# Attention in 64-row products, the two softmax groups back to back, the output projection first unsplit and then split, and the output in rows of 64

### What is the reference?

```python
# D_MODEL 1024, SEQ 512, 16 heads of 64, 4 key/value heads, D_FF 2816
def swa_mixer(h, w_qkv, q_gain, k_gain, sinks, w_o, rel_bias):
    q, k, v = split(h @ w_qkv)
    q, k = rms_norm(q, q_gain), rms_norm(k, k_gain)          # per head
    scores = einsum('bnqhgd,bnkhd->bnhgqk', q, k) * HEAD_DIM ** -0.5 + bias
    scores = where(valid, scores, -inf)                      # window, and keys before the sequence
    m = maximum(max(scores), sink)
    p = exp(scores - m)
    p = p / (sum(p) + exp(sink - m))
    return einsum('bnhgqk,bnkhd->bnqhgd', p, v) @ w_o

def conv_glu_ffn(h, w_up, conv_w, conv_b, w_down):
    g, val = split(causal_conv3(h @ w_up) + conv_b)
    return (silu(g) * val) @ w_down

h = h + swa_mixer(rms_norm(h, mix_norm[1]), ...)
h = h + conv_glu_ffn(rms_norm(h, ffn_norm[1]), ...)
```

### What was edited?

- Scores: each head is a product of its own over 64 rows and 196 columns, the two heads of a pair on rows 0 to 63 and 64 to 127 and into separate banks. `k_t` and `v_z` lose their zeros and the memsets of them. The one-row mask product goes; VectorE adds the key mask to the bias table (`mask_bias`) in the first down-projection stage.
- Values: each of the two key/value heads is a product of its own into 64 partitions.
- VectorE does the shift of group 1 right behind the normalisation of group 0; ScalarE now places the values. Scores of group 1 start inside the value projection.
- Output projection: the chunks of group 0 are whole, those of group 1 split, and the last four go half by half of the output.
- The gains of the second feed-forward norm are applied as h1 is evicted, and its split goes in pairs of tiles.
- The output goes out as rows 0 to 63 from SyncE and rows 64 to 68 from ScalarE.

```diff
@@ -101,7 +101,7 @@
-S_BANKS = ((0, 2, 3, 6), (4, 5, 7, 1))
+S_BANKS = ((0, 2, 3, 6), (4, 1, 5, 7))
 K_BANKS, VAL_BANKS = (2, 3), (5, 7)
@@ -109,7 +109,7 @@
 WHOLE = frozenset([C_UP1 + 4 * f + WHOLE_I for f in range(PAIRS // 2)] +
-                  [c + 4 + i for c in (C_Q, C_WO) for i in range(4)])
+                  [c + i for c in (C_Q + 4, C_WO) for i in range(4)])
 WO_BANKS = (2, 6)
@@ -181,8 +181,8 @@
         k_stat = sb("k_stat", [P, 3, 2 * KV_HEADS])
-        k_t = sb("k_t", [P, 2, 2, WIN])
-        v_z = sb("v_z", [P, 2, 2, 3, HD])
+        k_t = sb("k_t", [P, 2, 2, WIN])[:, 0]
+        v_z = sb("v_z", [P, 2, 2, 3, HD])[:, :, :, 0:2, :]
         q_s = sb("q_s", [P, D_MODEL])
...
@@ -449,8 +445,8 @@
                 half = slice(j * 512, (j + 1) * 512)
-                sp.dma_start(out[:, half], h1[0:NQ, half]).then_inc(out_stored, 16)
-            sp.wait_ge(out_stored, 16 * 2)
+                sp.dma_start(out[0:STEP, half], h1[0:STEP, half]).then_inc(out_stored, 16)
+            sp.wait_ge(out_stored, 16 * 4)
@@ -581,21 +577,19 @@
             pool.wait_ge(out_free, A_DN0 + KT)
-            for part in (k_t, v_z):
-                pool.memset(part[:], 0.0).then_inc(kv_zeroed, 1)
             pool.dma_start(valid_sb[0:NQ, :], valid).then_inc(valid_landed, 16)
...
             pool.wait_ge(rk_ready, 1)
-            for j in range(2):
-                eight = slice(8 * j, 8 * j + 8)
-                pool.wait_ge(q_mean, j + 1)
-                pool.tensor_tensor(q_stat[0:NQ, 2, eight], q_stat[0:NQ, 1, eight], half_neg[0:NQ, 0:8], ALU.pow)\
+            for n in range(4):
+                four = slice(4 * n, 4 * n + 4)
+                pool.wait_ge(q_mean, n // 2 + 1)
+                pool.tensor_tensor(q_stat[0:NQ, 2, four], q_stat[0:NQ, 1, four], half_neg[0:NQ, 0:4], ALU.pow)\
                     .then_inc(rq_ready, 1)
-            pool.wait_ge(o_full, 3)
-            pool.wait_ge(rq_ready, 2)
+            pool.wait_ge(o_full, 6)
+            pool.wait_ge(rq_ready, 4)
             pool.memset(act_s[:, :, :, 0:2].bitcast(F32), 0.0).then_inc(pads_q, 1)
@@ -747,11 +741,6 @@
             act.wait_ge(gated_lo, GROUPS)
-            act.wait_ge(rows_landed, 16)
-            act.activation(beyond[:].rearrange("p (x n) -> p x n", x=2),
-                           rowp[0:1, PR_KEYS:PR_KEYS + WIN].unsqueeze(1).broadcast_to([1, 2, WIN]), ACT.Copy)\
-                .then_inc(beyond_ready, 1)
-            act.activation(ones_r[:], ones[0:1, 0:NQ], ACT.Copy).then_inc(beyond_ready, 1)
             act.dma_start(bias[0:NQ, :, :],
@@ -811,21 +800,24 @@
             through(C_Q + 3)
-            act.wait_ge(kv_zeroed, 2)
             for t, n in ((0, P), (1, LAST_KEYS)):
...
             queries(0)
-            through(C_WO + 0)
+            through(C_WO + 4)
             act.wait_ge(k_turned, 4)
             act.wait_ge(gains_ready, 2)
-            for x in range(2):
-                part = slice(x * HD, (x + 1) * HD)
-                act.activation(k_t[part, :, x, :], ps[part, 6, 0:2 * WIN].rearrange("p (c n) -> p c n", c=2), ACT.Copy,
-                               scale=qk_gain[part, :]).then_inc(k_placed, 1)
+            act.activation(k_t.rearrange("p c n -> p (c n)"), ps[:, 6, 0:2 * WIN], ACT.Copy,
+                           scale=qk_gain[:]).then_inc(k_placed, 1)
             turned_q(0)
-            through(C_WO + 2)
+            through(C_WO + 6)
+
+            def place_v():
+                act.wait_ge(chunk_used, C_VAL + 2)
+                for t, n in ((0, P), (1, LAST_KEYS)):
+                    values = ps[0:n, VAL_BANKS[t], 0:KV_HEADS * HD].rearrange("p (c x d) -> p c x d", c=2, x=2)
+                    act.activation(v_z[0:n, t], values, ACT.Copy, scale=r_col[0:n, 2, t:t + 1]).then_inc(v_placed_z, 1)
@@ -843,28 +835,32 @@
+            def split_o(half):
+                two = slice(2 * half, 2 * half + 2)
+                act.wait_ge(o_full, 2 * half + 4)
+                act.activation(o_h[:, two, :].rearrange("p k n -> p (k n)"), ps[:, O_BANKS[1 + half], 0:2 * NQ], ACT.Copy)\
+                    .then_inc(o_hi, 1)
+
             exponents(0, 0)
+            queries(1)
             exponents(0, 1)
-            queries(1)
-            through(C_WO + 3)
             turned_q(1)
+            through(C_WO + 7)
+            place_v()
             turned_p(0, 0)
...
             through(C_UP1 + 0)
-            act.wait_ge(o_full, 1)
-            act.activation(o_h[:].rearrange("p k n -> p (k n)"), ps[:, O_BANKS[0], 0:4 * NQ], ACT.Copy)\
-                .then_inc(o_hi, 1)
             exponents(1, 0)
...
             turned_p(1, 0)
-            through(C_UP1 + 1)
             turned_p(1, 1)
+            split_o(0)
+            split_o(1)
             through(C_UP1 + 3)
...
                 act.wait_ge(h1_placed, j + 1)
-                for d in range(4 * j, 4 * j + 4):
-                    act.activation(hn_h[:, d, own], h1_t[:, d, :], ACT.Copy, scale=gain(PC_FFN + KT + d))\
-                        .then_inc(hn_hi, 1)
+                for d in (4 * j, 4 * j + 2):
+                    act.activation(hn_h[:, d:d + 2, own], h1_t[:, d:d + 2, :], ACT.Copy).then_inc(hn_hi, 1)
             for j in range(2):
@@ -900,6 +896,12 @@
+            for j in range(2):
+
+                act.wait_ge(added, j + 1)
+                half = slice(j * 512, (j + 1) * 512)
+                act.dma_start(out[STEP:, half], h1[STEP:NQ, half]).then_inc(out_stored, 16)
+
         @block.vector
@@ -1124,8 +1126,20 @@
+            def mask_bias(n):
+
+                four = slice(4 * n, 4 * n + 4)
+                if n == 0:
+                    dve.wait_ge(bias_landed, 16)
+                    dve.wait_ge(rows_landed, 16)
+                table = bias[0:NQ, four, 0:BACK]
+                dve.tensor_tensor(table, table, rowp[0:NQ, PR_KEYS:PR_KEYS + BACK].unsqueeze(1)
+                                  .broadcast_to([NQ, 4, BACK]), ALU.add).then_inc(bias_masked, 1)
+
             for m in range(KT):
                 advance(ahead_of(C_DN0, PAIRS, m))
+                if 3 <= m < 7:
+                    mask_bias(m - 3)
                 dve.wait_ge(chunk_used, last_chunk(C_DN0, PAIRS, m))
@@ -1176,26 +1190,18 @@
                                   .broadcast_to([n, KV_HEADS, HD]), ALU.mult).then_inc(k_scaled, 1)
-            through(C_VAL + 1)
             means_q(0)
-            through(C_WO + 1)
-
-            def place_v():
-                dve.wait_ge(chunk_used, C_VAL + 2)
-                dve.wait_ge(kv_zeroed, 2)
-                for t, n in tiles:
-                    values = ps[0:n, VAL_BANKS[t], 0:KV_HEADS * HD].rearrange("p (c x d) -> p c x d", c=2, x=2)
-                    dve.tensor_scalar(v_z[0:n, t, :, 0:3:2, :], values, r_col[0:n, 2, t:t + 1], None, ALU.mult)\
-                        .then_inc(v_placed_z, 1)
+            through(C_WO + 4)
             def shift_scores(c, half):
-                dve.wait_ge(rq_ready, c + 1)
+                dve.wait_ge(rq_ready, 2 * c + half + 1)
                 for i in range(4 * half, 4 * half + 4):
                     head = 8 * c + i
-                    dve.wait_ge(s_full, 4 * c + i // 2 + 1)
+                    if i % 4 == 0:
+                        dve.wait_ge(s_full, 8 * c + i + 4)
                     dve.scalar_tensor_tensor(out=s[0:NQ, c, i, :],
-                                             in0=ps[0:NQ, S_BANKS[c][i // 2], i % 2 * WIN:(i % 2 + 1) * WIN],
+                                             in0=ps[0:NQ, S_BANKS[c][i // 4 * 2 + i % 2], i // 2 % 2 * WIN:(i // 2 % 2 + 1) * WIN],
                                              scalar=q_stat[0:NQ, 2, head:head + 1], in1=bias[0:NQ, head, :],
@@ -1230,60 +1236,58 @@
-            def place_o(half):
+            def place_o():
+                dve.wait_ge(o_full, 2)
+                dve.tensor_copy(o_t[:].rearrange("p k n -> p (k n)"), ps[:, O_BANKS[0], 0:4 * NQ]).then_inc(o_placed, 1)
+
+            def split_o(half):
                 two = slice(2 * half, 2 * half + 2)
-                dve.wait_ge(o_full, half + 2)
-                dve.tensor_copy(o_t[:, two, :].rearrange("p k n -> p (k n)"),
-                                ps[:, O_BANKS[1 + half], 0:2 * NQ]).then_inc(o_placed, 1)
-
-            dve.wait_ge(bias_landed, 16)
+                dve.wait_ge(o_hi, half + 1)
+                dve.tensor_tensor(o_l[:, two, :].rearrange("p k n -> p (k n)"), ps[:, O_BANKS[1 + half], 0:2 * NQ],
+                                  o_h[:, two, :].rearrange("p k n -> p (k n)").bitcast(F32), ALU.subtract)\
+                    .then_inc(o_lo, 1)
+
+            dve.wait_ge(bias_masked, HEADS // 4)
             shift_scores(0, 0)
...
             scale_p(0, 0)
+            means_q(1)
             scale_p(0, 1)
-            means_q(1)
-            through(C_WO + 2)
-            place_v()
-            through(C_WO + 3)
+            shift_scores(1, 0)
             turned_p(0, 0)
             turned_p(0, 1)
-            shift_scores(1, 0)
```

(106 more changed lines are left out.)

### What did one profiled run look like?

How to read it: one execution, slowest core, us unless ns; L and a number is a source line. 1 busy time by engine, 2 the same in 40 slices (tenths; PEclk the granted TensorE clock), 3 DMA queues, 4 the chain that set the end, 5 groups by cost and what they waited for, 6 DMA issues and landing times. The chain is left out here.

```text
span 470.9 us, 7914 instructions; the slowest of 8 cores (468.4 to 470.9 us)
## 1 busy us (share of the span) xinstructions
PE 453.8 (96%) x2820; PEld 380.8 (81%) x2820; DVE 383.6 (81%) x648; ACT 308.1 (65%) x539; POOL 201.7 (43%) x219
## 2 busy tenths in 40 slices
PE   7899999998999999999999999999999999999994
PEld 7789999998999999999999999983754454444552
DVE  3677788897577999999999976689885888878993
ACT  5655578765346697878777634448652987767871
POOL 2335306766222133655656531263200287766840
PEclk9999999999999999999999999999999999999998
DMA  7999998663998878667676676673736899999970
GB/s 219 305 297 312 284 277 244 181 180 93 285 309 248 268 241 244 222 217 223 195 239 203 214 235 214 231 232 126 228 129 193 262 325 347 318 331 308 323 275 24
DMA packets 33498, 112.98 MB, mean 240 GB/s; under 512 B 3561, under 2 KB 6169, under 8 KB 33459
## 3 DMA queue, kind: packets, MB, share of 16 engines
q1 hardware_dynamic: 31104, 110.40, 74.2%
q10 hardware_dynamic: 2227, 2.03, 2.1%
q0 software_dynamic: 128, 0.05, 0.1%
HBM read 111.02 MB, written 1.45 MB: 239 GB/s over the span
## 5 line engine op out<-in xcount | busy, mean ns | idle before, releaser
L918 DVE TENSOR_TENSOR w_l<-raw_a,w_h 128x1024 fp32r<-128x1024 f32 x125 | 156.8, 1273 | 21.3 <-ACT w_h L645 21.0
L1342 PE MATMUL ps<-hn_s,w_h 128*128 128x392 f32 x480 | 142.4, 366 | 0.2
L645 ACT ACTIVATE w_h<-raw_a 128x1024 fp32r<-128x1024 f32 x125 | 128.9, 1050 | 8.9 <-DMA raw_a<-stream 6.9
L1343 PE MATMUL ps<-hn_s,w_l 128*128 128x196 f32 x480 | 121.1, 252 | 0.0
L1343 PEld LDWEIGHTS ps<-hn_s,w_l 128*128 128x128 f32 x480 | 91.7, 191 | 0.0
L1342 PE MATMUL ps<-act_s,w_h 128*128 128x392 f32 x304 | 89.2, 365 | 2.4 <-issue 1.4
L1342 PEld LDWEIGHTS ps<-hn_s,w_h 128*128 128x128 f32 x480 | 90.1, 188 | 1.1 <-issue 0.8
L1343 PE MATMUL ps<-act_s,w_l 128*128 128x196 f32 x304 | 76.8, 252 | 0.0
L918 DVE TENSOR_TENSOR w_l<-raw_b,w_h 128x1024 fp32r<-128x1024 f32 x54 | 66.7, 1257 | 12.1 <-ACT w_h L645 12.0
L1342 PEld LDWEIGHTS ps<-act_s,w_h 128*128 128x128 f32 x304 | 57.1, 188 | 3.5 <-issue 1.8
L1343 PEld LDWEIGHTS ps<-act_s,w_l 128*128 128x128 f32 x304 | 58.1, 191 | 0.0
(11 more groups left out here) (198 smaller groups left out, 786.9 us busy)
## 6 DMA issues: line engine op xcount, KB each, us to landing
raw_a<-stream SPq DMA_DIRECT2D x134, 512.0 KB, 6.7
raw_b<-stream SPq DMA_DIRECT2D x64, 512.0 KB, 6.4
mix_w<-ws_t SPq DMA_DIRECT2D x4, 520.0 KB, 8.0
mix_b<-b_s SPq DMA_DIRECT2D x4, 392.0 KB, 8.7
rel_lines<-line_sb ACTq DMA_DIRECT2D x1, 1138.5 KB, 15.5
raw_a<-stream SPq DMA_DIRECT2D x4, 256.0 KB, 7.8
bias<-rel_lines ACTq DMA_DIRECT2D x1, 845.2 KB
first<-x_first SPq DMA_DIRECT2D x1, 544.0 KB, 4.8
```

The costliest lines, as they stand in the source:

```text
L645: act.activation(halves(c)[0], raw(c), ACT.Copy).then_inc(hi_split, 1)
L918: dve.tensor_tensor(halves(c)[1], raw(c), halves(c)[0].bitcast(F32), ALU.subtract)\
L1342: pe.matmul(both, stat_h, mov, start=start, stop=False)
L1343: return pe.matmul(both[:, 0], stat_l, mov_h, start=False, stop=stop)
```

### How fast was the old version?

| | us |
|---|---|
| time, median of 3 runs | 473.07 (472.2 to 473.71) |
| the profiled execution, its own time | 472.92 |
| its span on the slowest core | 470.9 (cores 468.4 to 470.9) |
| TensorE busy | 453.8 (96%) |
| VectorE busy | 383.6 (81%) |
| ScalarE busy | 308.1 (65%) |
| GpSimd busy | 201.7 (43%) |
| DMA | 112.98 MB, mean 240 GB/s |

### What did the forecast say?

The prediction took TensorE work to bound attention, if VectorE's softmax keeps up, and the output transfer to bound the end. It summed 473.1 - 5.5 (attention and h1 gains, net) - 2.0 (output) = 465.6 us, range 462.5 to 469.0.

### What happened to the run time?

The kernel now needs 0.91% more time.

The changed kernel takes 477.43 us (median of 4 runs, 476.55 to 478.47) against 473.39 us before (4 runs, 472.2 to 474.24). The ratio is 1.0091, with a 95% interval of 1.007 to 1.0111: it is slower by 0.9%, where 1.6% faster was forecast. The profiled execution took 478.47 us; its span on the slowest core, core 5, is 476.6 us, and the cores lie between 470.5 and 476.6 us, where those of before lay between 468.4 and 470.9 us. Two of the kernels measured further down also had executions 29 to 51 us longer, with four cores at a granted clock of 0.81 to 0.94; the medians in this document are those of the others.

The account below looks back on a forecast made before the run.

Parts of the forecast that it names:

- a late placement of group 0's output: Attention: VectorE does a maximum and four shifts before placing the first output group, about 1.3 us of TensorE idle.
- three splits ahead of the first h1 addition: Before the first h1 addition: three weight splits come first, a new wait of about 1.7 us.
- attention and the gains of h1: Net saving of about 5.5 us from scores, values and folded gains, less the new waits.
- The forecast's own terms: Saved: scores 5.8, values 2.0, gains folded into h1's eviction 1.0 us; lost: waits of 1.3 and 1.7 us.
- Scores in 64 rows: Attention scores: mask product gone, halves side by side, a pair about 0.4 instead of 1.13 us, 5.8 us less.
- Values in 64 columns: Attention value products: 2.0 us in group 0, about the same in group 1, both halve: 2.0 us less.
- The two forecast waits: TensorE waits for group 0's late output placement, about 1.3 us, and splits before the first h1 addition, about 1.7 us.
- The output in rows of 64: Kernel's end: the output transfer should spread over more DMA engines, taking 2 us off the 4.5 us wait.
- The masking that VectorE took over: Mask work moves into the down-projection before attention, said not to be short of VectorE time.
- should only shift: Second feed-forward stage: expected only to shift, with no saving or loss in the sum.
- The way to the other side: Attention: 64-row products don't overlap, softmax waits and masking eat the mask's 2.6 us, output gains nothing: 475 us; slower 0.03.

### Why was the prediction wrong?

The change made the kernel 0.9% slower (477.43 us against 473.39), and 465.6 us had been forecast.

**The main cause.** ScalarE takes its work in program order. The change makes the last four output-projection chunks the ones that are split (taken apart by ScalarE and VectorE before TensorE multiplies them), and puts the splits of chunks 4 to 6 ahead of the keys' placement and of the exponents of group 0. Their ring buffers are held by query chunks 4 to 6, which aren't split and are free only when TensorE has multiplied them. So ScalarE waited 4.1 us and then 8.5 us for weights that had not landed, and TensorE waited 3.3 us for the keys and 5.4 us for the queries of group 1 (3.7 to 4.4 us on the other cores). After each hole the granted clock was at or near 0.5 for 3 to 6 us on the slowest core, which cost another 4.5 us by an estimate from the stretches at the lower clock. The time from the first score to the second up-projection bears it out: 43.6 us with 8.6 us idle on this core, against 34.1 us with 3.4 us idle at full clock once the splits are moved, so 4.4 us more without the idle time. With the splits of the output projection moved behind the softmax and the products and the order of the softmax as changed, the kernel took 466.38 us, 11.0 us less; with only the first moved it took 473.07 us. The cause by itself does the same to the kernel before: one wait of ScalarE for output-projection chunk 6 before the exponents made it 480.89 instead of 472.62 us. The Trainium skill, "PSUM — Partial Sum Buffer", section "Engine vs sequencer instructions", says that the queues of ScalarE, VectorE and GpSimd are strict FIFO; by that rule, the trace agrees, the exponents began only at 340.0 us although the input of the first half was ready at 331.7 us: only once the split of 337.6 us and a table load of 1.3 us were done.

**The step that failed.** The prediction listed the new waits as two, a late placement of group 0's output (1.3 us) and three splits ahead of the first h1 addition (1.7 us). Both are waits for VectorE. ScalarE's order, and when the weights of a split land, stand nowhere in it: the waits of TensorE for ScalarE, 3.3 and 5.4 us and the lower clock behind them, were put at nothing. That could be read beforehand: the diff changes which chunks are whole, the load of a chunk waits for the chunk ten places ahead in the stream, and those chunks were the ones that TensorE held longest.

**What of the sum held.** The kernel with the splits moved is what the prediction described: it saved 6.2 us (466.38 against 472.62) of the forecast 7.5, of which 5.5 were for attention and the gains of h1 and 2.0 for the output. That it comes within 1 us of 465.6 is partly luck, as the parts err both ways and the kernel before was itself 0.5 us faster than when the forecast was made. The forecast's own terms (5.8 + 2.0 + 1.0 saved, 1.3 + 1.7 lost) also give 5.8 and not 5.5. By stretches of TensorE, in us, over the eight cores of one execution each:

| | before | changed | changed, splits moved |
|---|---|---|---|
| first score to the second up-projection | 38.0 | 39.3 to 43.6 | 34.1 (six cores), 35.7 (two) |
| from there to the first output addition | 101.9 to 102.7 | 101.4 to 101.5 | 101.4 to 101.5 |
| from there to the end | 6.5 to 6.6 | 4.0 to 4.1 | 4.0 to 4.1 |

- Scores in 64 rows: predicted 0.4 instead of 1.13 us for each pair of heads. Group 0 took 1.48 us (323.00 to 324.48) for four pairs where it took 4.42 (323.67 to 328.09) before; half of group 1 took 0.81. The two halves do run side by side. The Trainium skill, "TensorE: Matmul & The Clock Gate", section "Part 3: Packing small matmuls — row/col tiling", says that matmuls in separate row groups run concurrently; the 1.48 us agree.
- Values in 64 columns: predicted to halve. For group 1 each of two products went from 1.0 to 0.62 us (360.34 to 360.96), so it saved a little less.
- The two forecast waits: 1.49 us instead of 1.3 for the output of group 0 and 1.68 instead of 1.7 for h1. They were close in the changed kernel, and with the splits moved both were 1.7 us. What was not in the sum is the lower clock behind the first: on the slowest core of that kernel, and on one other, the eight products behind it took 5.35 us of records instead of 3.65.
- The output in rows of 64: predicted 2 us, measured 2.9 us when done alone (469.71 against 472.62), 2.5 us by the stretch to the end. By difference, the rest of the change gives 3.3 us and not 5.5 us once the splits are moved. Most of the missing 2.2 us is the clock: the first two stretches save 4.5 us together on the cores where it stayed up, and 1.7 us less on the two where it fell. The masking that VectorE took over didn't delay attention: the scores began at 321.5 to 323.1 us with the splits moved and at 321.9 to 323.9 us before.
- The second feed-forward stage "should only shift": from the start of its up-projection to the first output addition it took 102.7 us before (361.68 to 464.36) and 101.4 us after (371.20 to 472.57), so it shifted, and gained the 0.7 us wait before its whole chunk (on the other seven cores of before it was 101.9 to 102.0 us).

**The way to the other side** that the prediction named was another: 64-row products that don't overlap, with softmax waits of 4 to 5 us behind VectorE, 475 us in all. The products do overlap; the range of 462.5 to 469.0 us left out the way that came true. A chance of 0.03 for slower was too small for a change that moves every engine's order around a ring of buffers.

**Why the slowest core is hit hardest.** The spans of the cores lie 2.5 us apart before and 6.1 us after, and the time is that of the slowest. Behind the first hole the clock fell on seven of the cores, and query chunk 6, which holds the buffer of the third late load, was done 4.8 to 5.1 us after the scores began; on the core with the shortest span, where the scores ran at full clock, it was 3.4 us. What sets the slowest core apart is that the load then took 4.9 us to land, where the others had 3.3 to 3.9; why isn't shown. Its wait for the queries of group 1 was 5.4 us, on the others 3.7 to 4.4.

### What carries over to other kernels?

Work that waits for a prefetched buffer must stand behind everything urgent in an in-order engine, unless the buffer surely is full. When a diff changes which buffers are held longest, or moves a split ahead of anything, follow for each such chunk who holds its slot, when that one is released, and when the load then lands (3.7 to 4.9 us after the release on the slowest core here), before counting the engine's busy time. A hole in TensorE is to be priced with the clock that follows it, and the last output transfer is worth a look at its rate: cut into 64 rows and a rest of 5 it gave 2.9 us here.

### What did the runs show of the hardware that was not expected?

- The lower clock can cost more than the idle time ahead of it: in the kernel before with one wait of ScalarE added, TensorE was busy for 1.75 and 1.48 us of two stretches of 3 us (two waits, 2.8 us), and the granted clock was then 0.50 from 340 to 352 us, although it was busy throughout from 343 us on. Over the eight cores the same 2.7 to 3.2 us of waits cost 2.0 to 5.8 us more by the clock. In the changed kernel the full clock was back 3 to 8 us after TensorE had work again, and in the profiled execution with the splits moved it fell behind a wait of 1.7 us on two cores out of eight.
- The output of 69 rows moved at 37 to 79 GB/s, that of 64 rows at up to 219 GB/s, and the wait for it was 1.8 instead of 4.5 us; the 16 DMA engines were busy for 0.1 to 0.2 of their time with it, and for up to 0.9 with 64 rows. The Trainium skill, "DMA: Bandwidth & Descriptors", section "Why a DMA increments its semaphore by 16 and not by 1", says that a transfer uses the largest number of engines up to 16 that divides the slowest dimension of both its sides. By an estimate from that rule 69 rows would go by 3 engines, which is 0.19 of the 16, and 64 rows by all 16. The busy shares agree, though they don't count the engines one by one.
